# Low parts of weights after the residual update, an opening without GpSimd's subtractions, and a mask added by TensorE

## What was changed

There are four parts. (1) At the end of the six adaptive stages, the low part of the next stage's second piece is made after the residual update and not before it; the first folds of squares come two tiles later, and ScalarE's table loads for logarithm and exponential move ahead of the update. (2) In the eight plain stages the fold of the squares of tiles 6 and 7 is left out: ScalarE squares them one by one and TensorE sums both. (3) In the opening VectorE makes the low parts of pieces 0, 1 and 2, GpSimd none; the second pair of modulation weights is loaded ahead of `x`; eight filler products instead of six stand ahead of the first stage. (4) In the differential attention (kind "A") TensorE adds the mask by a product of the identity with the mask into the score banks, as for kind "C"; VectorE's addition is gone, the maxima and exponentials read the banks, and the scores of a unit wait for the exponentials of the unit before.

```diff
@@ sync @@
-            first(0)
+            for kt in range(2):
+                first(kt)
             sp.dma_start(x_in, a["x"].rearrange("(b p) d -> p b d", p=P)).then_inc(x_loaded, 16)
             weights(0)
-            first(1)
+            first(2)
             weights(1)
@@ gpsimd @@
-            for n in (0, 2):
-                pool.wait_ge(hi_ready, n + 1)
-                if n:
-                    pool.wait_ge(lo_ready, n)
-                pool.tensor_tensor(w_lo[:, n, :], w_raw[:, n, :], w_hi[:, n, :].bitcast(F32),
-                                   ALU.subtract).then_inc(lo_ready, 1)
@@ scalar: finish_update of plain stages @@
-                    for j in range(4):
+                    for j in range(3):
                         bank_summed(act, st, j)
                         act.activation(work[:, 2 * j:2 * j + 2, :], acc_pair(j), ACT.Square).then_inc(sq_ready, 1)
                         if j < 2:
                             gained(j)
+                    bank_summed(act, st, 3)
+                    act.activation(work[:, 6, :], acc(6), ACT.Square).then_inc(sq_single, 1)
+                    act.activation(work[:, 7, :], acc(7), ACT.Square).then_inc(sq_ready, 1)
                     gained(2)
-                    if st["key"][0] == "ffn":
-                        logs_and_exps()
                     inv_rms(e)
@@ scalar: ffn and ffn_scaled @@
+                logs_and_exps()
                 hi_ahead(n + 3 * CHUNKS - 1 + 2)
                 finish_update(st)
@@ vector: fold_sums @@
-                dve.wait_ge(sq_ready, 4 * e + 4)
-                dve.tensor_tensor(work[:, 6, :], work[:, 6, :], work[:, 7, :], ALU.add).then_inc(sq_added, 1)
@@ vector: finish_update @@
+                next_piece = st["piece"] + PIECES[st["key"][0]] + 1
                 if st["second"]:
+                    if st["key"][0] == "ffn":
+                        lo_ahead(next_piece)
                     fold_sums(st)
...
-                    if kt in (1, 5):
-                        dve.wait_ge(sq_ready, 4 * (st["sq"] + 1) + (kt + 1) // 2 - kt // 5)
-                        k = kt // 5 * 2
+                    if kt in (3, 5):
+                        dve.wait_ge(sq_ready, 4 * (st["sq"] + 1) + kt // 2)
+                        k = kt - 3
                         dve.tensor_tensor(work[:, k, :], work[:, k, :], work[:, k + 1, :], ALU.add).then_inc(sq_folded, 1)
                 dve.wait_ge(sq_ready, 4 * (st["sq"] + 1) + 3)
                 dve.tensor_tensor(work[:, 4, :], work[:, 4, :], work[:, 5, :], ALU.add).then_inc(sq_folded, 1)
+                lo_ahead(next_piece)
@@ vector: opening @@
-                    if kt == 5:
-                        dve.wait_ge(lo_ready, 1)
+                    if kt == 3:
+                        lo_ahead(0)
+                    elif kt == 4:
                         lo_ahead(1)
                         lo(0)
...
+                lo_ahead(2)
@@ vector: masked @@
-                        link(dve.tensor_tensor(sc[:, h, :], score_banks(st, u)[h][:, 0:384], a_mask[:, :], ALU.add))
-                    chained()
-                    for k, (lo_c, hi_c) in enumerate(SEG):
-                        link(dve.tensor_reduce(stat[:, 2 * k:2 * k + 2], sc[:, :, lo_c:hi_c], AX_X, ALU.max))
+                        link(dve.tensor_reduce(stat[:, 2 * k + h:2 * k + h + 1], score_banks(st, u)[h][:, lo_c:hi_c],
+                                               AX_X, ALU.max))
@@ tensor: sum_folded @@
-                    pe.wait_ge(sq_added, rest)
-                    last = pe.matmul(MISC[:, 0:T], ones[:, :], work[:, 6, :], start=False, stop=True)
+                    pe.wait_ge(sq_single, rest)
+                    pe.matmul(MISC[:, 0:T], ones[:, :], work[:, 6, :], start=False, stop=False)
+                    pe.wait_ge(sq_ready, 4 * e + 4)
+                    last = pe.matmul(MISC[:, 0:T], ones[:, :], work[:, 7, :], start=False, stop=True)
@@ tensor: scores @@
-                    if kind == "C" and u != SCORES_MOVE[kind]:
+                    if u != SCORES_MOVE[kind]:
                         pe.wait_ge(p_ready, st["soft"] + u)
...
-                if kind == "C":
+                if kind != "B":
+                    mask = a_mask_r if kind == "A" else c_mask_r
                     for h in range(2):
-                        pe.matmul(banks[h][:, 0:384], ident_r[:, :], c_mask_r[:, :], start=True, stop=False,
+                        pe.matmul(banks[h][:, 0:384], ident_r[:, :], mask[:, :], start=True, stop=False,
                                   skip_group_check=True)
@@ tensor: before the first stage @@
-            stay_active(6)
+            stay_active(8)
```

More of the change, by code:

```diff
@@ L224, in build @@
         c_mask = sb("c_mask", [P, 384])
+        a_mask_r = sb("a_mask_r", [P, 384], F32R)
         c_mask_r = sb("c_mask_r", [P, 384], F32R)
@@ L273, in build @@
         sq_single = sem("sq_single")
-        sq_added = sem("sq_added")
         ag_ready = sem("ag_ready")
@@ L411, in build @@
         nb = arena(11776, 2, 2, 384)
-        sc_of = [arena(10240, 2, 384), arena(14400, 2, 384)]
         pr_of = [arena(11008, 2, 384), arena(16784, 2, 384)]
@@ L502, in weights @@
                 sp.dma_start(w_raw[:, n, :], a["ws"][n]).then_inc(raw_loaded[n], 16)
-            first(0)
+            for kt in range(2):
+                first(kt)
             sp.dma_start(x_in, a["x"].rearrange("(b p) d -> p b d", p=P)).then_inc(x_loaded, 16)
             weights(0)
-            first(1)
+            first(2)
             weights(1)
-            for kt in range(2, KT - 1):
+            for kt in range(3, KT - 1):
                 first(kt)
@@ L673, in normalise @@
                 squares_of_update(st["up"])
-                if SUB.get(st["key"]) in (1, 3, 4):
-                    logs_and_exps()
                 inv_rms(st["sq"])
@@ L776, in ffn @@
                 body(n + 2 + RING * (CHUNKS - 2), None, c0 + CHUNKS - 1)
-                hi_ahead(n + 3 * CHUNKS - 1 + 2)
                 if st is plan.steps[0]:
@@ L781, in ffn @@
                         act.activation(t[:, :], rope_w[2 + 2 * k], ACT.Sin).then_inc(rope_ready, 1)
+                logs_and_exps()
+                hi_ahead(n + 3 * CHUNKS - 1 + 2)
                 finish_update(st)
@@ L884, in exponentials @@
             def exponentials(st, u):
-                pr, stat, sc = pr_of[u % 2], stat_of[u % 2], sc_of[u % 2]
+                pr, stat = pr_of[u % 2], stat_of[u % 2]
                 act.wait_ge(negm_ready, st["soft"] + u + 1)
@@ L892, in exponentials @@
                     for h in range(2):
-                        src = score_banks(st, u)[h][:, lo_c:hi_c] if st["key"][0] == "C" else sc[:, h, lo_c:hi_c]
-                        ins = act.activation(pr[:, h, lo_c:hi_c], src, ACT.Exp,
+                        ins = act.activation(pr[:, h, lo_c:hi_c], score_banks(st, u)[h][:, lo_c:hi_c], ACT.Exp,
                                              bias=stat[:, 4 + 2 * k + h:5 + 2 * k + h],
@@ L1463, in opening @@
                         factor(kt - 1)
-                    if kt > 5:
-                        lo(2 * kt - 10)
+                    if kt in (4, 5, 6):
+                        lo(2 * kt - 7 - (kt == 6))
                     total(kt, 1)
-                    if kt >= 5:
-                        lo(2 * kt - 9)
+                    if kt in (4, 7):
+                        lo(kt - 2)
                     add_bias(kt)
@@ L1478, in ffn @@
                     normalise(st)
-                if st is plan.steps[0]:
-                    dve.wait_ge(lo_ready, 3)
-                else:
+                if st is not plan.steps[0]:
                     lo_ahead(n + 2)
@@ L1592, in ffn @@
                 nchain[0] += CHUNKS
-                lo_ahead(n + 3 * CHUNKS - 1 + 2)
                 finish_update(st)
@@ L1691, in masked @@
             def masked(st, u):
-                kind, stat, sc = st["key"][0], stat_of[u % 2], sc_of[u % 2]
+                kind, stat = st["key"][0], stat_of[u % 2]
                 dve.wait_ge(s_ready, st["att"] + u + 1)
@@ L1696, in masked @@
                     dve.wait_ge(w_ready, st["soft"] + u - 1)
-                if kind == "C":
-                    for k, (lo_c, hi_c) in enumerate(SEG):
[L1699 to L1702, removed]
+                for k, (lo_c, hi_c) in enumerate(SEG):
                     for h in range(2):
-                        link(dve.tensor_tensor(sc[:, h, :], score_banks(st, u)[h][:, 0:384], a_mask[:, :], ALU.add))
-                    chained()
-                    for k, (lo_c, hi_c) in enumerate(SEG):
-                        link(dve.tensor_reduce(stat[:, 2 * k:2 * k + 2], sc[:, :, lo_c:hi_c], AX_X, ALU.max))
+                        link(dve.tensor_reduce(stat[:, 2 * k + h:2 * k + h + 1], score_banks(st, u)[h][:, lo_c:hi_c],
+                                               AX_X, ALU.max))
                 chained()
@@ L1854, in hybrid @@
```

(20 more changed lines are left out.)

## The computation

```python
# first model, twice: FFN, mixer (hybrid LRU+SSD, or mLSTM), FFN
mod = (silu(c) @ ada_w[layer] + ada_b[layer]).reshape(bsz, 3, 3, D)[:, :, :, None, :]
h = rms_norm(x, norm_g[layer, sub]) * (1 + mod[:, sub, 1]) + mod[:, sub, 0]
x = x + HALF_STEP * (1 + mod[:, sub, 2]) * swiglu(h, w_gate, w_up, w_down)   # mixer: factor 1
...
x = rms_norm(x, final_norm_g)
# second model, four times: attention (differential, stick-breaking, window, differential), FFN
m = attention(rms_norm_2(x, gains[i, 0]))
x = x + rms_norm_2(m, gains[i, 1])
x = x + rms_norm_2(swiglu_2(rms_norm_2(x, gains[i, 2]), ...), gains[i, 3])

def diff_attention(...):     # 8 heads of two query/key pairs, 64 wide
    sc = einsum('bqhcd,bkhcd->bhcqk', qb, k) * scale
    p = softmax(where(causal, sc, -inf), axis=-1)
    wts = p[:, :, 0] - lam * p[:, :, 1]
    return einsum('bhqk,bkhe->bqhe', wts, v)
```

## Baseline

| | |
|---|---|
| median of 3 runs | 2512.08 us (2507.91 to 2520.58) |
| profiled execution, time | 2520.81 us |
| profiled execution, span | 2519.0 us |
| TensorE products (PE) busy | 2427.5 us, 96% |
| VectorE (DVE) busy | 1746.7 us, 69% |
| ScalarE (ACT) busy | 1196.0 us, 47% |
| GpSimd (POOL) busy | 99.4 us, 4% |
| share of PE in the chain that ended last | 82% |

### One profiled run, no edit

The page is one execution under the profiler, slowest core; times in us unless marked ns, Lnnn a source line. Parts: engine busy times, 40 slices in busy tenths (PEclk is TensorE's granted clock), DMA queues, the critical chain, the costliest instruction groups (busy, mean ns, idle before and its releaser), DMA issues.

```text
span 2519.0 us, 46538 instructions
## 1 busy us (share of the span) xinstructions
PE 2427.5 (96%) x19291; PEld 2330.8 (93%) x19291; DVE 1746.7 (69%) x2242; ACT 1196.0 (47%) x1488; POOL 99.4 (4%) x168
## 2 busy tenths in 40 slices
PE   6999999999999999999998999999998999998998
PEld 5999988999999989999888999889997899987998
DVE  6887878776777866655686656667667666686655
ACT  5334864333433655433456434654344633546433
POOL 2110000000010000000000000100000000000000
PEclk9999999999999999999999999999999999999999
DMA  8886455787788432455432554435552355432552
GB/s 311 322 315 241 151 220 182 270 289 258 250 289 277 161 124 100 157 186 191 151 124 108 198 189 151 151 118 184 185 181 85 118 200 183 154 130 103 200 195 88
DMA packets 75417, 471.49 MB, mean 187 GB/s; under 512 B 8616, under 2 KB 9000, under 8 KB 26664
## 3 DMA queue, kind: packets, MB, share of 16 engines
q1 hardware_dynamic: 56288, 400.79, 44.2%
q0 software_dynamic: 18432, 67.12, 7.7%
q10 hardware_dynamic: 584, 2.00, 0.2%
HBM read 468.83 MB, written 1.05 MB: 187 GB/s over the span
## 4 chain that ended last, share of the span: by engine, by line
PE 82%; DVE 9%; ACT 6%; issue 2%; DMA 1%; SPq 0%; ACTq 0%; DVEq 0%
PE bank L2163 23%; PE bank L2165 23%; PE bank L2164 23%; ACT w_hi L617 2%; PE bank L2174 2%; PE bank L2169 2%; DVE w_lo L1246 2%; PE bank L2170 2%; ACT ARENA L894 1%; DVE ARENA L1435 1%; PE bank L2241 1%; DVE XT L1349 1%; DVE ARENA L1707 1%; DVE ARENA L1704 1%; DMA ARENA<-in_first 1%
## 5 line engine op out<-in xcount | busy, mean ns | idle before, releaser
L1246 DVE TENSOR_TENSOR w_lo<-w_raw,w_hi 128x2048 fp32r<-128x2048 f32 x369 | 845.7, 2293 | 342.9 <-ACT w_hi L617 341.6
L617 ACT ACTIVATE w_hi<-w_raw 128x2048 fp32r<-128x2048 f32 x371 | 708.0, 1912 | 542.6 <-PE bank L2165 528.1
L2163 PE MATMUL bank<-h_hi,w_hi 128*128 128x256 f32 x3376 | 952.7, 282 | 1.5 <-DVE w_lo L1246 0.8
L2165 PE MATMUL bank<-h_hi,w_lo 128*128 128x256 f32 x3376 | 943.1, 279 | 0.0
L2164 PE MATMUL bank<-h_lo,w_hi 128*128 128x256 f32 x3376 | 942.5, 279 | 0.0
L2163 PEld LDWEIGHTS bank<-h_hi,w_hi 128*128 128x128 f32 x3376 | 633.7, 188 | 9.2 <-issue 8.7
L2164 PEld LDWEIGHTS bank<-h_lo,w_hi 128*128 128x128 f32 x3376 | 633.9, 188 | 3.6 <-issue 3.3
L2165 PEld LDWEIGHTS bank<-h_hi,w_lo 128*128 128x128 f32 x3376 | 634.5, 188 | 0.0
L2163 PE MATMUL bank<-d_hi,w_hi 128*128 128x256 f32 x1920 | 544.8, 284 | 8.7 <-issue 4.5
L2165 PE MATMUL bank<-d_hi,w_lo 128*128 128x256 f32 x1920 | 540.3, 281 | 0.0
L2164 PE MATMUL bank<-d_lo,w_hi 128*128 128x256 f32 x1920 | 539.9, 281 | 0.0
(11 more groups left out here) (389 smaller groups left out, 2353.8 us busy)
## 6 DMA issues: line engine op xcount, KB each, us to landing
w_raw<-in_ws SPq DMA_DIRECT2D x371, 1024.0 KB, 4.8
ada_wbuf<-in_ada POOLq DMA_DIRECT2D x128, 512.0 KB, 5.1
ARENA<-in_first SPq DMA_DIRECT2D x8, 1024.0 KB, 19.9
work<-in_x SPq DMA_DIRECT2D x1, 1024.0 KB, 9.5
ARENA<-in_wax ACTq DMA_DIRECT2D x1, 1024.0 KB, 4.8
out_y<-ARENA SPq DMA_DIRECT2D x4, 256.0 KB, 2.1
ARENA<-in_wg ACTq DMA_DIRECT2D x1, 768.0 KB
c_rows<-in_c SPq DMA_DIRECT2D x1, 512.0 KB, 5.3
```

The source lines that it names most:

```text
L617: act.activation(w_hi[:, slot, :], w_raw[:, slot, :], ACT.Copy).then_inc(hi_ready, 1)
L1246: dve.tensor_tensor(w_lo[:, s, :], w_raw[:, s, :], w_hi[:, s, :].bitcast(F32), ALU.subtract).then_inc(lo_ready, 1)
L2163: pe.matmul(o, whi, xhi, start=start, stop=False, skip_group_check=True)
L2165: return pe.matmul(o, wlo, xhi, start=False, stop=stop, skip_group_check=True)
```

## Measured

Change in run time: -1.5%.

The change makes the kernel faster by more than was forecast: 2471.62 us (median, 2469.70 to 2478.66) against 2509.99 us before (2497.84 to 2520.58), a ratio of 0.9854 with a 95% interval of 0.9824 to 0.9884.

The account below looks back on a forecast made before the run. TensorE was taken to set the time nearly everywhere. Opening -3.5, adaptive updates -12, plain stages -4 and differential attention +5.5 us sum to -14 us: 2498 us predicted, range 2489 to 2511 us.

Parts of the forecast that it names:

- the first cause named: End of the six adaptive stages: with the low part behind the residual update, the update ends earlier; -12 us, the largest term.
- 2 us a stage for this part: Updates of the six adaptive stages: end near 228.8 instead of 231.3 us, less about 0.5 us; net about 2 us each.
- 0.5 us a stage for what the low part would return over the inverse root: Adaptive stages: the 2.29 us low part, now over the sum and inverse root, gives back about 0.5 us of the gain.
- The opening: Start of the kernel: about 8.4 us of stretched reductions go, three 2.29 us subtractions move to VectorE; counted as -3.5 us.
- the third piece was said to start about when its low part was there: Opening: products start some 4 us earlier, but VectorE's last low part ends just before the third piece, about when GpSimd's did.
- The mask: Differential attention, sixteen units in two stages: 32 more TensorE products at 0.17 us each, +5.5 us.
- the additions that leave VectorE are off the path: Differential attention: the 32 mask additions VectorE no longer makes were taken to save no time.
- The plain stages' shorter fold: Eight plain stages: last fold becomes one more product, and four table loads leave the path from squares to inverse root; -4 us.
- the gain of 0.5 us a stage: Eight plain stages: the saving claimed for each from the dropped fold and the moved table loads, about 0.5 us.
- The feared other side: Low part delays each normalisation 2.29 us, differential-attention scores stall TensorE 1 us a unit: about 2525 us; slower-by-over-0.5% chance 0.05.

## Afterwards

### Why the prediction was wrong

The direction was right, and so was the first cause named, but 14 us were forecast and 38.4 measured. A feed-forward stage of the second model takes 181.4 us (fast) or about 188 us, and which of the two falls out anew in each execution. The kernel before and the changed one have one trace each with three fast stages of four. These two differ by 2506.6 - 2474.5 = 32.1 us. Of that, -20.7 us lie in the gaps between TensorE's last product of an adaptive stage and its first of the next (55.9 to 35.2 us for the six), -8.3 us in the opening and first stage (229.06 to 220.72), -5.7 us in the two differential attentions (259.8 to 254.1), 0 in the gaps behind the plain stages, and +2.6 us elsewhere. The other 6.3 us of the medians' difference are not assigned; executions of one kernel differ by more than that.

**The main cause is the new order at the end of the six adaptive stages.** VectorE used to make the next stage's low part (2.29 us, and only once ScalarE had the high part) before it touched the residual. With only that low part put back ahead of the update, the changed kernel took 2489.35 us against 2474.90, and the six gaps grew from 35.2 to 48.1 us. With only the new order (and its folds and table loads) put into the kernel before, it took 2485.90 us against 2513.89, and the gaps fell from 54.7 and 55.9 to 34.8 us. The prediction took 2 us a stage for this part, 12 in all; it was 3.4 us a stage, 20.7 in all. What it priced, the low part's place, came out near its size: 12.9 us, some 2.1 us a gap at full clock (7.62 to 5.54 us). The step that failed is the rest of the sum over these stages, where two terms were put at nothing.
- The folds. Between its second and third update VectorE used to wait for the first square, in each of the six gaps; the line is from the first of them, before. With the folds two tiles later this wait is gone, and a gap at full clock is 7.62 us and not 8.41 even with the low part ahead of the update: 0.8 us, some 4.7 in all. The table loads weigh little: a gap of before with one is as long as a gap without.

```profile
228.40 0.43 DVE L1355 TENSOR_TENSOR work<-work 128x256 f32<-128x256 f32 x1 [0.69 <-ACT work L638]
```

- The clock. Before, TensorE waited for the folds behind the late update (15.5 us over twelve waits), and in two of the six gaps of each trace the granted clock fell from 2.4 to 1.2 GHz, so that the sums of squares and part of the fillers ran at half speed. The third gap was 10.07 us long where it lost the clock and 8.41 us where it kept it, the first 10.51 and 8.82 us: 1.7 us a fall, so some 3.4 us for two falls (an estimate from these two gaps). In both traces of the changed kernel no such gap loses its clock, and the third is 5.54 us long. The Trainium skill, "TensorE: Matmul & The Clock Gate", section "Part 1: The HAM clock gate", has the array's clock at half rate by default, with activity releasing it to the full rate; the two levels seen here agree.

The forecast also took 0.5 us a stage for what the low part would return over the inverse root. It returned nothing: in the first stage it ended at 223.73 us and the inverse root at 223.84.

**The opening was taken for 3.5 us and gave about 7 to 8.** The step that failed: the third piece was said to start about when its low part was there, before as after. Before, GpSimd's low part was ready at 45.5 us, yet the third piece started only at 51.9. What held it was the second piece: TensorE waited 3.4 us, until 46.97 us, for the low part of the activation's sixth tile, which VectorE made behind the reduction stretched to 5.59 us, and then ran at half clock from 47.9 to 51.4 us. The line gives that wait of TensorE in the trace of before (total us, times, longest):

```profile
PE bank L2174 <- DVE h_lo L1452: 3.4, 1, 3.4
```

After, the third piece started at 44.8 us, 0.6 us of wait for the low part included. So nearly the whole 8.4 us of stretch counted, and only the end of the last low part was exposed. With GpSimd's subtractions, the old load order and the six fillers put back, start and first stage took 227.2 us against 220.0 and 220.7. The Trainium skill, "GPSIMD Engine Reference", section "1. Specifications", has GpSimd share its memory interface with VectorE when the latter reads two on-chip inputs. The reduction reads two, and the trace agrees: 5.3 to 5.6 us beside GpSimd, 1.22 us alone.

**The mask was taken for 5.5 us lost and gave about 5.** This is the largest miss, about 11 us, and its sign was wrong. The cost was sized fairly: 32 products of 338 ns that overlap were put at 0.17 us each, and in the stage's first unit the scores follow the last product of the projections by 0.55 us with the two mask products and by 0.21 us without. What failed is the step "the additions that leave VectorE are off the path". At the end of a differential attention TensorE has little left but the last units (busy 2.02 of the 5 us from 1326 us on, before) and waits for their weights. There the two additions (1.02 us) and the maxima (1.01 us) were a chain that ended in the exponentials; reading the maxima from the masked banks takes 1.14 us in all. The idle time before had cost the clock too: 10.2 us at half clock in each of the two stages, now 3.4 us. With the addition back on VectorE the stages took 258.9 us against 254.1, and 10.2 us at half clock each. Between that kernel and the first trace of the changed one, the mask products cost 2.4 us a stage up to this last wait, and from there on the stage is 4.9 and 4.7 us shorter. The trace doesn't separate how much of the kept clock is the shorter wait and how much the added products themselves.

**The plain stages' shorter fold was taken for -4 us and gave nothing** (the seven gaps behind them were 35.2 and 35.6 us before, 35.5 and 35.7 after). The step that failed is the gain of 0.5 us a stage: four of these gaps grew and three shrank. Behind an attention a gap grew from 4.68 to 4.91 us: TensorE was still at the sums of the first tiles, and its one more product in full float32 costs more than VectorE's fold did, most of which had hidden behind those sums. Behind a feed-forward stage most gaps fell by 0.3 us, from 5.48 to 5.18, because the table load of 1.28 us had stood in front of the logarithm. Of the four lines below the first two are before, the third and fourth after, around the same gap (timeline; square of the last tiles to logarithm, 2.64 us and 2.34 us):

```profile
2176.77 0.60 ACT L729 ACTIVATE work<-bank 128x512 f32<-128x512 f32 x1 [0.76 <-PE bank L2165]
...
2179.41 0.47 ACT L653 ACTIVATE lnb<-bank,eps_c 128x256 f32<-128x256 f32 x1
```

```profile
2137.13 0.38 ACT L725 ACTIVATE work<-bank 128x256 f32<-128x256 f32 x1 [0.54 <-PE bank L2156]
...
2139.47 0.47 ACT L647 ACTIVATE lnb<-bank,eps_c 128x256 f32<-128x256 f32 x1 [0.95 <-PE bank L2251]
```

**The range was too narrow for what falls out anew in each execution.** The first trace of before had one fast feed-forward stage of four, that of the change three: 13.2 us of the 49.6 us between those two spans are that. The kernel before ran between 2497.84 and 2524.65 us.

**The feared other side did not come.** The low part did not delay the inverse root, and the scores of the differential attention, now bound to the exponentials of the unit before, did not stall TensorE: the two stages became shorter.

### What to carry to other kernels

At a boundary where everything waits for one short serial chain, order each engine's queue so that work for later, however ready, stands behind the link of that chain; here 2.3 us of early preparation cost some 2.1 us, six times. Look inside the chain for waits of the same kind: a fold placed one step too early cost another 0.8 us each time. A wait of TensorE is priced at more than its length where the granted clock falls behind it (1.7 us a fall here). An addition on an engine with much idle time can still be on the path at a stage's tail, and moving it to TensorE paid although TensorE is busy 96% of the span. Before two spans are compared, look whether the same stage has the same pace in both.

### What the hardware showed beyond expectation

- Products of 128x256 follow each other every 113 or 118 ns for a whole feed-forward stage of the second model, at full granted clock in both cases; a stage takes 181.4 or about 188 us. The feed-forward stages of the first model kept to 118 ns in all eight traces. The same program gave different patterns in two traces (fast, slow, fast, fast and then fast, fast, fast, slow). What picks the pace stays open; no run was aimed at it.
- The time at half clock varies between traces of one program as well: 54.6 and 64.9 us for the kernel before, 17.1 and 34.1 us for the changed one.
- A fall of the clock lengthens just what follows the wait: with the low part ahead of the update the sums of squares took 3.77 us in a gap that had lost its clock, against 2.41 us for the same eight instructions in the gap behind the first stage, before, at a clock of 1.00.
